# The first four tiles' final norm, split over GpSimd and ScalarE, in a two-block kernel

## What was changed

ACT and POOL take over the products of tiles 0 to 3. POOL multiplies each of these tiles in place by `grow` once ACT has copied it. ACT multiplies it in place by its column of factors, which it reads as the scale of a Copy. DVE computes the factors of all four tiles in one call, ahead of the last head tile's gating. In the diff NH is 4.

```diff
 # scalar (ACT)
+            def scale_rows(*tiles):
+                for t in tiles:
+                    w.wait_ge(*at("out0"))
+                    w.wait_ge(*at("gained", t))
+                    act.activation(x3[t][:], x3[t][:], ACT.Copy, scale=stat[:, t:t + 1]).then_inc(*did(("x3", t, 0), ("x3", t, 1)))
+
             split_heads([6])
             multiply_out(4)
+            root(slice(0, NH), "out0")
+            scale_rows(0, 1)
             split_heads([7])
-            root(slice(0, 2), "out0")
-            root(slice(2, 4), "out2")
+            scale_rows(2, 3)
             multiply_out(5)
 # vector (DVE)
-            def norm_rows(tiles):
+            def norm_columns(tiles):
                 columns = slice(tiles[0], tiles[-1] + 1)
                 w.wait_ge(*at("x3_square", tiles[-1], 1))
                 dve.tensor_tensor(stat[:, columns], part[:, columns, 0], part[:, columns, 1], ALU.add).then_inc(*did())
                 own()
                 mean(columns, f"out{tiles[0]}")
                 inverse(columns, f"out{tiles[0]}")
+
+            def norm_rows(tiles):
+                norm_columns(tiles)
                 own()
 ...
             heads_inverse(6, 6)
             gate_heads([6])
+            norm_columns(range(NH))
             heads_inverse(7, 7)
             gate_heads([7])
-            norm_rows([0, 1])
-            norm_rows([2, 3])
             norm_rows([4, 5])
 # gpsimd (POOL)
             pool.memset(gates_raw[:], 0.0).then_inc(*up("pool_done", ("cleared",)))
+            w.wait_ge(*at("gain"))
+            for t in range(NH):
+                w.wait_ge(*at("x3_copy", t, 1))
+                pool.tensor_tensor(x3[t][:], x3[t][:], grow[:], ALU.mult).then_inc(*up("pool_done", ("gained", t)))
```

## The computation

```
y_a = mlstm_branch(...) * silu(z_a)
x = x + concatenate([y_a, y_b, y_c], axis=-1) @ w_out
return rmsnorm(x, final_norm_g)

def rmsnorm(x, g):
    y = x * rsqrt(mean(x * x, axis=-1, keepdims=True) + EPS)
    return y * g
```

## Baseline

| | |
|---|---|
| median of 3 runs | 2352.71 us (2352.01 to 2354.86) |
| the profiled execution's own time | 2352.68 us |
| its span in the profile | 2350.9 us |
| mean granted PE clock | 0.997 of full speed |
| PE busy | 2329.2 us, 99% |
| DVE busy | 1605.0 us, 68% |
| ACT busy | 946.9 us, 40% |
| POOL busy | 163.3 us, 7% |

### One profiled run, no edit

The page is one execution under the profiler, slowest core; times in us unless marked ns, Lnnn a source line. Parts: engine busy times, 40 slices in busy tenths (PEclk is TensorE's granted clock), DMA queues, the critical chain, the costliest instruction groups (busy, mean ns, idle before and its releaser), DMA issues.

```text
span 2350.9 us, 26426 instructions
## 1 busy us (share of the span) xinstructions
PE 2329.2 (99%) x10516; PEld 1890.6 (80%) x10516; DVE 1605.0 (68%) x2273; ACT 946.9 (40%) x1523; POOL 163.3 (7%) x119
## 2 busy tenths in 40 slices
PE   9999999999999999999999999999999999999998
PEld 7778778687788888888888888888878877888887
DVE  8899699599788754576666777755658444562377
ACT  6552452442612632354443554533342232222364
POOL 0000000000000000013333223210000000000000
PEclk9999999999999999999999999999999999999999
DMA  4202102112031111314444543542212111212222
GB/s 141 59 16 62 63 30 75 36 36 86 23 104 54 45 45 45 112 50 156 158 149 151 199 155 124 175 142 72 64 38 57 44 37 45 59 45 56 70 84 84
DMA packets 255555, 190.87 MB, mean 81 GB/s; under 512 B 17600, under 2 KB 220736, under 8 KB 255432
## 3 DMA queue, kind: packets, MB, share of 16 engines
q1 hardware_dynamic: 255432, 189.19, 25.8%
HBM read 153.99 MB, written 35.16 MB: 80 GB/s over the span
## 4 chain that ended last, share of the span: by engine, by line
PE 87%; DVE 8%; ACT 4%; issue 1%; DMA 0%; SPq 0%; DVEq 0%; ACTq 0%
PE bank L797 27%; PE bank L799 26%; PE bank L798 26%; PE bank L908 3%; DVE q_all L3114 1%; DVE v L2181 1%; PE bank L1172 1%; DVE c_in_t L2510 0%; PE bank L1154 0%; PE bank L1036 0%; ACT whi L1305 0%; DVE uc L2433 0%; DVE h_lo L2071 0%; ACT un_hi L1321 0%; ACT bank L1531 0%
## 5 line engine op out<-in xcount | busy, mean ns | idle before, releaser
L797 PE MATMUL bank<-h_hi,whi 128*128 128x512 f32 x1472 | 581.4, 395 | 1.1 <-DVE wlo L2058 0.6
L799 PE MATMUL bank<-h_hi,wlo 128*128 128x512 f32 x1472 | 574.2, 390 | 0.0
L798 PE MATMUL bank<-h_lo,whi 128*128 128x512 f32 x1472 | 573.7, 390 | 0.0
L797 PEld LDWEIGHTS bank<-h_hi,whi 128*128 128x128 f32 x1472 | 277.1, 188 | 63.2 <-issue 2.3
L798 PEld LDWEIGHTS bank<-h_lo,whi 128*128 128x128 f32 x1472 | 277.0, 188 | 59.5 <-issue 2.6
L799 PEld LDWEIGHTS bank<-h_hi,wlo 128*128 128x128 f32 x1472 | 276.8, 188 | 58.4
L2052 DVE TENSOR_TENSOR wlo<-raw,whi 128x1024 fp32r<-128x1024 f32 (+2 forms) x153 | 178.1, 1168 | 136.5 <-ACT whi L1305 136.0
L1305 ACT ACTIVATE whi<-raw 128x1024 fp32r<-128x1024 f32 (+2 forms) x153 | 154.3, 1013 | 222.3 <-PE bank L799 173.1
L797 PE MATMUL bank<-c_hi_t,ghi 128*128 128x512 f32 x448 | 174.5, 390 | 0.2 <-DVE bank L2619 0.2
L798 PE MATMUL bank<-c_lo_t,ghi 128*128 128x512 f32 x448 | 174.3, 389 | 0.0
L799 PE MATMUL bank<-c_hi_t,glo 128*128 128x512 f32 x448 | 174.3, 389 | 0.0
(11 more groups left out here) (421 smaller groups left out, 4321.7 us busy)
## 6 DMA issues: line engine op xcount, KB each, us to landing
raw<-in_w_in SPq DMA_DIRECT2D x90, 512.0 KB, 3.7
ff_dram<-tmp SPq DMA_DIRECT2D x100, 256.0 KB, 2.1
raw<-in_w SPq DMA_DIRECT2D x36, 512.0 KB, 3.9
unit_raw<-in_w SPq DMA_DIRECT2D x28, 512.0 KB, 4.1
c_in_t<-ff_dram SPq DMA_DIRECT2D x24, 512.0 KB, 5.4
c_in_b<-ff_dram SPq DMA_DIRECT2D x18, 512.0 KB, 5.3
raw<-in_w_b_out SPq DMA_DIRECT2D x16, 384.0 KB, 3.0
raw<-in_w_out SPq DMA_DIRECT2D x11, 512.0 KB, 3.5
```

What stands on the lines that cost most here:

```text
L797: pe.matmul(target, lh, rh, start=start, stop=False, skip_group_check=True)
L798: pe.matmul(target, lh, rl, start=False, stop=False, skip_group_check=True)
L799: last = pe.matmul(target, ll, rh, start=False, stop=stop and point is not None, skip_group_check=True)
```

## On the chip

The edit hardly moved the run time (+0.15%).

| | before | after |
|---|---|---|
| median of 20 runs each | 2352.98 us (2351.08 to 2355.80) | 2356.32 us (2355.22 to 2357.53) |
| ratio, 95% interval | | 1.0015 (1.0009 to 1.0021) |
| span of the profiled execution | 2350.9 us | 2355.0 us |

What follows compares the result with a forecast made beforehand. TensorE made 87% of the chain, but DVE and ACT bounded the changed end, from about 2284 us. +2.24 + 1.46 - 0.54 = +3.2 us gave 2355.9 us, own range 2354.7 to 2356.9, 8 in 10 from 2352.1 to 2358.8.

Steps and rivals of the forecast that it cites:

- Tile 1: POOL's product near 2290 us delays DVE's last-head product L3137, on the chain up to PE's wait at 2302.80: +2.24 us.
- Tile 2: POOL's product ends while DVE is in a reciprocal, before the gating at 2307.92: no cost, by 0.17 us.
- Tile 3: POOL's product from 2316.2 us delays DVE's first gating product at 2317.09, and all that follows on DVE: +1.46 us.
- norm_columns: Ahead of the last tile's reciprocal, DVE waits for ACT's square root, so the large reciprocal starts later: +2.0 us.
- ACT's products and the end: ACT's four products delay multiply_out(5); DVE waits 3.92 us, loses 2.0, saves 6.46: -0.54 us at the end.
- Rival (c): DVE's one-input reciprocals and POOL's products also block each other: +8.9 us, 2361.6 us; chance 0.08.
- Rival (d): PE's granted clock falls behind new gaps, under tile 7 or earlier: +1 to +3 us on top, 2357.9 us; chance 0.08.
- Squares of tile 7 that wait for PE: Sign of being wrong at the end; the forecast had PE finish tile 7 with 1.0 us to spare.
- Rival (a): The forecast itself: POOL stalls DVE's two-SBUF-input products behind tiles 1 and 3, +3.2 us; chance 0.62.

Runs made afterwards that it cites:

- E2: Kernel before plus only the four POOL products, DVE still multiplying by the weights (output wrong): ratio 1.0018 to before, stretch 74.36 us.
- E3: Changed kernel with POOL's products of tiles 1, 2 and 3 held back until DVE enters a reciprocal: ratio 1.0000 to before, stretch 69.43 us.
- E6: Changed kernel with 9 extra 128x128 matmuls on PE ahead of its wait for ACT's square in chunk 6: ratio 1.0012 to before, stretch 72.75 us.
- E9: Changed kernel with only tile 1's POOL product held back until chunk 6's reciprocal: ratio 1.0010 to before, stretch 72.13 us.
- E1: Changed kernel without the four POOL products (rows of tiles 0 to 3 lack the weights): ratio 0.9997 to before, stretch 69.45 us.
- E8: Changed kernel with E5's order of the tail, POOL's products starting as soon as ACT has copied the tile: ratio 1.0000 to before, stretch 70.65 us.
- E10: Changed kernel with only tile 3's POOL product held back until a DVE reciprocal: ratio 1.0008 to before, stretch 72.22 us.
- E7: Changed kernel with each POOL product cut into two of 128x512: ratio 1.0008 to before, stretch 71.66 us.
- E4: Changed kernel with 20 extra 128x128 matmuls on PE ahead of its wait for ACT's square in chunk 6: ratio 1.0020 to before, stretch 74.71 us.
- E5: E3 with the tail reordered: factors, root, ACT's products and multiply_out(5) put earlier: ratio 0.9982 to before, stretch 66.32 us.

## Review

### Why the prediction was right, point by point

**Tile 1, forecast +2.24: measured +2.03.** The place, the order of access and the way on to PE's wait were right. The size was 0.21 too large, nearly all of it POOL's product: it takes 2.35 us, not 2.5, and ran 2.21 us (2290.69 to 2292.90) behind the end of DVE's product, where I had 2.4. The estimate of 2.36 from the Trainium skill's figure ("GPSIMD Engine Reference", "3.1 Elementwise — side-by-side cycle accounting"), which I had set aside, fits the three products that didn't wait (2.35, 2.36 and 2.40).

**Tile 2, nothing: right** after, E2 and E3. In after the margin was 1.24 us (POOL ended at 2310.05, the gating began at 2311.29) and not 0.17, since PE's slower pair held DVE back and not ACT's copy. Where that pair kept its length, in E6, the margin was 0.23 (2308.41 and 2308.64). E9 shows what the same product costs when it starts some 1.8 us later than its copy allows (2305.9 for 2304.1).

**Tile 3, forecast +1.46: measured +1.34**, again because POOL's product is shorter than 2.5 us (2.40 here).

**norm_columns, forecast +2.0: measured +2.00.** The large reciprocal starts 2.61 us behind the start of the low part at 2331.89, against 0.61 before (2327.18 to 2327.79).

**ACT's products and the end.** Two take 2.19 us; 2.21 were forecast. DVE waits 3.80 us for multiply_out(5), forecast 3.92. The account of the end closes at -0.59, forecast -0.54; E1 and E3 show it free of POOL (69.45 and 69.43 against 70.04).

**Rival (c), reciprocals that stop POOL: refuted** by the reciprocals of 3.34 us beside POOL's 2.35 to 2.40 in after and E3. In the rule of the Trainium skill ("SBUF — State Buffer", "SBUF: two separate sides") only its half on two SBUF inputs is at work in these runs (L3147 took 2.46 us for 0.43).

**Rival (d), PE's clock: this is where the forecast was short.** I gave it 0.08, since I had read a fall only behind 4 us and more without a matmul. It came behind a wait of 2.32 to 2.33 us in each of the four traces that have this wait (after, E2, E8, E10), for +0.95 three times and +0.74 once. It was not seen behind 1.24 us (E7), 1.06 (E9) or 0.3. Ahead of tile 7, where I had placed its price, a wait of 1.75 to 1.77 us left the clock alone in six of seven traces, and where it fell (after), PE's tile 7 came 0.39 us late for ACT and the end did not move: 10.46 us from the low part to the last pair there and in E3. Squares of tile 7 that wait for PE were one of the prediction's signs of being wrong; this sign appeared here, and in no other trace that keeps after's order.

So the sum of the forecast's own terms was 0.38 us too high (2.78 for 3.16), and the term that it left out of the sum is 0.95. The two errors cancel in part: the stretch grew by 3.73, 0.57 more than forecast. That the median came out within 0.4 us of 2355.9 is in part this luck. Rival (a)'s mechanism, with its two places, is shown by E1, E2 and E3; what happened is (a) with (d)'s fall of the clock, at 2305 us and not under tile 7.

### What to carry to other kernels

Work given to GpSimd was free here only where no VectorE instruction with two SBUF inputs was due on the critical chain while it ran. So look for a row where both run, and start the GpSimd instruction beside something that was not held: here a one-input reciprocal (3.34 us beside GpSimd as without it), or an instruction with an input in PSUM (0.68 us in the earlier trace rows). The same four products cost 4.3 us or nothing, by their moment. And work taken off a busy engine gains nothing while that engine then waits: here a gain beyond 0.6 us came only when ACT's products and multiply_out(5) were put ahead of what DVE waits for.

### What the runs showed beyond that

The clock also makes part of the spread between executions. The stretch began at 2275.5 to 2276.0 us in E1, E3, E4, E5, E6, E8 and E9, whose clock fell only once before it, and at 2276.91, 2277.11 and 2278.72 in before, E7 and E2, where it had fallen once more near 1689 us, behind a run of sixteen matmuls of one column; the prediction overlooked this fall in the trace before. After had an additional fall in its first 20 us and began it at 2277.31; E10 had none and still began at 2276.55. Busy time in that stretch, with the clock as the last number but two, of E3 and then of before:

```profile
1688.00:1692.00 4.00, 4.00 (x21) 3.19 (x20) 3.77 (x9) 1.86 (x4) 0.00 (x0) 1.00 0.25 76
```
```profile
1688.00:1692.00 4.00, 4.00 (x14) 3.02 (x13) 3.77 (x8) 1.99 (x4) 0.00 (x0) 0.67 0.16 47
```

Before did 14 matmuls there and E3 21. From the start of the one-column run (1684.06 us in before, 1684.43 in E3) to PE's first matmul behind its gap near 1708 us it takes 24.58 to 24.62 us in the three traces with the fall and 23.00 to 23.03 in the nine without: the fall costs 1.6 us. The code up to that point is the same in all, and the one-column run as well, so why the clock falls behind it in three of twelve stays open. Single profiles thus differ by a microsecond or more ahead of the change, and the stretch is the better measure for an effect of this size. The rest of the spread, such as that of E10, has other causes, which were not looked for.
